# Expert weights in 1 MB loads through sixteen slots instead of 2 MB loads through eight

## The chip, the cores and the metric

The kernel runs on one core of one Trainium2 chip. The metric is the device time of one execution in microseconds (us), the median of several runs. TensorE is PE in the profile, VectorE DVE, ScalarE ACT, GpSimd POOL, SyncE SP.

## The reference: what is computed

One layer of a hybrid backbone over 256 tokens (128 context, 128 latent) of width 1024, in float32. A mixer (attention, convolution, mLSTM, gates, an output projection) comes first. What matters here is the second sub-layer, in which each token goes to 4 of 32 experts:

```python
D_MODEL = 1024
N_EXPERTS = 32
TOP_K = 4
D_EXPERT = 1024
...
    logits = (t @ lp['w_router'] + lp['b_router']).astype(jnp.float32)
    top_val, top_idx = lax.top_k(logits, TOP_K)
    gate = jax.nn.softmax(top_val, axis=-1).astype(x.dtype)
...
    def expert_block(args):
        xb, e = args
        hgu = xb @ w_gu[e] + b_gu[e]
        h_glu, h_lin = jnp.split(hgu, 2, axis=-1)
        h_glu = jnp.minimum(h_glu, SWIGLU_LIMIT)
        h_lin = jnp.clip(h_lin, -SWIGLU_LIMIT, SWIGLU_LIMIT)
        act = (h_lin + 1) * (h_glu * jax.nn.sigmoid(SWIGLU_ALPHA * h_glu))
        return act @ w_down[e] + b_down[e]
```

Each expert has 8 MB of up weights (`w_gu`, 1024 x 2048) and 4 MB of down weights (`w_down`, 1024 x 1024). All 32 experts are loaded: 402.65 million bytes, 192 loads of 2,097,152 bytes.

## The kernel before, in words

The program is written engine by engine, with semaphores by hand. SP issues every weight load, in the order of its program. First come the 38 chunks of the trunk (the mixer's weights), then the experts' chunks.

**The ring.** Expert weights go through `expert_ring`, eight slots (`EXPERT_RING`) of 128 partitions x 4096 floats (`CHUNK`), 2 MB each. An expert has six chunks (`PER_EXPERT`): four of `w_gu` (`GU_CHUNKS`), two of `w_down` (`DN_CHUNKS`). `load_expert(e, i, j)` (L325 to L333) loads chunk j of expert e into slot (6e + j) mod 8 and counts on the semaphore `expert_in[e % 2][j]`. `_experts` lays the weights out so that a chunk is one piece of memory, each partition's row 16 KB long.

**What lets SP load.** `later_expert` (L348 to L356) waits, ahead of each load, on `chunk_used`, a count that PE raises once it has read a chunk. Two chunks of the next expert (`AHEAD`, 4 MB) fit into the ring beside the six of the current one. The other four take the slots of the current expert's first chunks, so they wait for those chunks' use in that expert's *last* pass.

**Passes.** An expert works on its tokens in passes of up to 32 (`SLOTS`). An expert with more tokens has more passes, all over the same weights in the ring. A table that is computed on the chip, in `tab`, says how many; on these inputs there are 44 passes for 32 experts. PE's program for one pass is `expert_pass`: the up product chunk by chunk (L1557), with the bias of the down product (L1563) after the first chunk and the gather of the next pass's tokens (L1482) after the third; the previous pass's scatter (L1497); the turning of the activation (L1488); the down product chunk by chunk (L1589); the next pass's up bias (L1518). A wait for `expert_in` stands ahead of each chunk, and `chunk_used` is raised behind it:

```python
                for j in range(GU_CHUNKS):
                    pe.wait_ge(expert_in[e % 2][j], turn * (8 * TURN) + 16 * (e // 2 + 1))
                    for i in range(2):
                        k = 2 * j + i
...
                        for q in range(GROUPS):
                            ins = pe.matmul(up_sum(q), mo["xg"][:, k % 2, k // 2, :], up_weights(expert_slot(e, j), i, q),
                                            start=False, stop=k == KD - 1, skip_group_check=True)
                    ins.then_inc(S["chunk_used"], 1)
```

A matmul of the program stands as two in the trace, so that a chunk of `w_gu` is 16 matmuls of 128x512 there and a chunk of `w_down` 32 of 128x256; a pass has 64 of each.

Of the kernel before, what the change touches and what calls it, by code (L numbers as in the profile page):

```python
# [15 lines left out]
D = 1024  # L16
KD = D // P
# [11 lines left out]
GROUPS = P // SLOTS  # L29
QW = D // GROUPS  # L30
MAX_PASS = NE + TOK * TOPK // SLOTS
# [6 lines left out]

CHUNK = 4096
RING = 6  # L40
EXPERT_RING = 8
PER_EXPERT = 6
AHEAD = EXPERT_RING - PER_EXPERT
TURN = 4
GU_CHUNKS, DN_CHUNKS = 4, 2
MOD_GROUPS, MOD_CHUNKS = 3, 4
PROJ = ["cu", "cg", "qa", "ka", "va", "qm", "km", "vm", "om"]
EARLY = 5
# [39 lines left out]
def hybrid_layer(nc, trunk_w, w_gu, w_down, x_t, params, w_gate, b_gate, m_init, k_ctx_t, v_ctx,  # L88
                 c_init_t, rpb, w_router, b_router, b_gu, b_down,
                 y_t, k_new_t, v_new_t, c_new, n_new, m_new):  # L90
    with ExitStack() as ctx:
# [3 lines left out]
        def sem(name):  # L95
            return ctx.enter_context(nc.semaphore(name))
# [2 lines left out]

        big = sb("big", [P, RING * CHUNK + 4 * len(PROJ) * TOK])  # L100
        ring = big[:, 0:RING * CHUNK].rearrange("p (r c) -> p r c", r=RING)
        expert_ring = big[:, 0:EXPERT_RING * CHUNK]
        x = sb("x", [P, KD, TOK])
        h = sb("h", [P, KD, TOK])
        par = sb("par", [P, N_PAR])
# [108 lines left out]

        chunk_in = [sem(f"chunk_in{i}") for i in range(RING)]

        expert_in = [[sem(f"expert_in{o}_{j}") for j in range(PER_EXPERT)] for o in range(2)]
        S = {}

        def S_(names):  # L220
# [37 lines left out]
        def expert_slot(e, j):  # L258

            return (e * PER_EXPERT + j) % EXPERT_RING  # L260

        def late_bank(t):
            return bank[2 + t % 2][:, 0:TOK]
# [29 lines left out]
        def table(eng, at, lo, hi):  # L293
            return eng.value_load(tab[0:1, bass.ds(at, 1)], min_val=lo, max_val=hi)
# [5 lines left out]
        def _(sp):  # L300
# [25 lines left out]
            def load_expert(e, i, j):  # L326


                slot = expert_slot(i, j)
                w, at = (w_gu, j) if j < GU_CHUNKS else (w_down, j - GU_CHUNKS)  # L330
                sp.dma_start(expert_ring[:, slot * CHUNK:(slot + 1) * CHUNK],
                             w[bass.ds(e, 1), at, :, :].rearrange("o p n -> (o p) n")
                             ).then_inc(expert_in[i % 2][j], 16)  # L333

            for j in range(PER_EXPERT):
                sp.wait_ge(S["chunk_used"], N_TRUNK - RING + j + 1)
                load_expert(0, 0, j)
            sp.dma_start(bgu, b_gu).then_inc(S["bgu_in"], 16)  # L340
            sp.wait_ge(S["merge_read"], 3 * KD)
# [5 lines left out]

            def later_expert(e, i, begin=0):  # L348

                passes = {j < AHEAD: table(sp, e + (T_BEFORE - (j < AHEAD)), 1, MAX_PASS)  # L350
                          for j in (range(begin, PER_EXPERT, PER_EXPERT - 1) if begin < AHEAD else (begin,))}
                for j in range(begin, PER_EXPERT):

                    used = j - AHEAD + 1 - PER_EXPERT * (j >= AHEAD)
                    sp.wait_ge(S["chunk_used"], passes[j < AHEAD] * PER_EXPERT + (N_TRUNK + used))
                    load_expert(e, i, j)  # L356
# [718 lines left out]
        def _(pe):  # L1075
# [424 lines left out]

            def up_weights(slot, i, q):

                at = slot * CHUNK + i * 2 * D
                return expert_ring[:, at:at + 2 * D].rearrange("p (u n) -> p u n", u=2)[:, :, q * QW:(q + 1) * QW]

            def down_weights(slot, i, q):

                at = slot * CHUNK + i * D + q * QW
                return expert_ring[:, at:at + QW]

            def up_sum(q):
# [33 lines left out]
            def expert_pass(n, turn, e):  # L1545


                pe.wait_ge(S["xg_ready"], n + 1)
                for j in range(GU_CHUNKS):
                    pe.wait_ge(expert_in[e % 2][j], turn * (8 * TURN) + 16 * (e // 2 + 1))  # L1550
                    for i in range(2):
                        k = 2 * j + i
                        if k == 1:

                            pe.wait_ge(S["y_kept"], n + 1)
                        for q in range(GROUPS):
                            ins = pe.matmul(up_sum(q), mo["xg"][:, k % 2, k // 2, :], up_weights(expert_slot(e, j), i, q),  # L1557
                                            start=False, stop=k == KD - 1, skip_group_check=True)
                    ins.then_inc(S["chunk_used"], 1)

                    if j == 0:
                        for q in range(GROUPS):
                            ins = pe.matmul(bank[7][q * SLOTS:(q + 1) * SLOTS, 0:QW], mo["esel"],  # L1563
                                            bdn[:, q * QW:(q + 1) * QW], start=True, stop=False)
                        ins.then_inc(S["biased"], 1)
                    if j == 2:
                        gather(n + 1)
                pe.wait_ge(S["gath_kept"], n + 2)
                turn2(4, QW, mo["gath"], "xg_turned")
# [9 lines left out]

                pe.wait_ge(S["actt_kept"], n + 1)  # L1580
                for j in range(DN_CHUNKS):
                    pe.wait_ge(expert_in[e % 2][GU_CHUNKS + j], turn * (8 * TURN) + 16 * (e // 2 + 1))
                    for i in range(4):
                        k = 4 * j + i
                        if k == KD - 1:

                            pe.wait_ge(S["esel_ready"], n + 2)
                        for q in range(GROUPS):
                            ins = pe.matmul(bank[7][q * SLOTS:(q + 1) * SLOTS, 0:QW], mo["actt"][:, k % 2, k // 2, :],  # L1589
                                            down_weights(expert_slot(e, GU_CHUNKS + j), i, q),  # L1590
                                            start=False, stop=k == KD - 1)
                    ins.then_inc(S["chunk_used"], 1)
# [122 lines left out]
```

## Time and profile before

| what | value |
|---|---|
| median of three runs | 1341.3 us (1338.13 to 1344.09) |
| the profiled execution's own time | 1339.44 us |
| its span in the trace | 1337.7 us |
| PE busy with matmuls | 1130.8 us, 85% of the span |
| bytes moved by DMA | 475.68 MB, 356 GB/s over the span |
| mean granted clock of TensorE | 0.945 of full speed |
| loads of expert weights | 192 of 2,048 KB (128 `w_gu`, 64 `w_down`) |

The profiled execution is 1.86 us under the median, and its span is 1.7 us under its own time. The experts' first pass begins at 401 us of the span and the last load of weights lands at 1319 us. The DMA rate in a slice is the sum over the core's 16 DMA engines; a DMA share near 1.00 means that all sixteen are moving data all the time. A busy PE is not PE at its peak: ends of matmuls are modelled.

### The profile page before, as it was taken

What the parts mean: (1) busy time and instruction counts of PE and PEld (TensorE: products, weight loads), DVE (VectorE), ACT (ScalarE), POOL (GpSimd) and SP (SyncE); (2) the same over time, 40 slices, a digit from 0 to 9 for tenths busy, and PEclk for the clock granted to TensorE, in tenths of its full rate; (3) what the DMA queues carried; (4) which work ended last, traced back from release to release, by engine and by line L of the source; (5) the groups of instructions that cost most, each with busy time, mean ns of one, the idle gap of its engine ahead of it and who ended that gap; (6) DMA issues with size and microseconds to landing.
All of it is one profiled execution on the core that took longest, in us unless ns stands there. A gap on an engine that the chain in (4) does not pass through costs nothing.

```text
span 1337.7 us, 25232 instructions
## 1 busy us (share of the span) xinstructions
PE 1130.8 (85%) x10226; PEld 581.3 (43%) x10227; DVE 282.0 (21%) x861; ACT 263.8 (20%) x568; POOL 6.3 (0%) x24
## 2 busy tenths in 40 slices
PE   6999999999999968986897797866696688879785
PEld 4777887788863312332332233222232232323232
DVE  2298234420341100111111011010010011111013
ACT  2221135311031211211122121111121121112121
POOL 1000000000000000000000000000000000000000
PEclk9999999999979998998999899888898899989998
DMA  9998331343458999999999999999999999999994
GB/s 397 423 377 350 126 126 64 119 153 126 167 222 362 391 428 395 391 431 427 429 410 430 427 429 429 427 429 429 428 429 429 428 428 429 426 428 428 428 428 201
DMA packets 35341, 475.68 MB, mean 356 GB/s; under 512 B 3884, under 2 KB 5292, under 8 KB 6478
## 3 DMA queue, kind: packets, MB, share of 16 engines
q1 hardware_dynamic: 33328, 472.88, 84.6%
q10 hardware_dynamic: 1982, 2.36, 0.5%
q8 instruction: 23, 0.38, 0.1%
q14 instruction: 8, 0.07, 0.0%
HBM read 473.13 MB, written 2.10 MB: 355 GB/s over the span
## 4 chain that ended last, share of the span: by engine, by line
PE 50%; DMA 40%; DVE 5%; issue 2%; ACT 2%; DVEq 1%; SPq 0%
DMA big<-in_w_down 25%; DMA big<-in_w_gu 15%; PE bank L1557 14%; PE bank L1091 12%; PE bank L1589 6%; PE bank L1304 3%; PE bank L1105 2%; PE bank L1518 2%; DVE big L776 2%; PE bank L1482 2%; ACT h L408 1%; PE bank L1563 1%; PE bank L1150 1%; PE bank L1488 1%; PE bank L1081 1%
## 5 line engine op out<-in xcount | busy, mean ns | idle before, releaser
L1557 PE MATMUL bank<-big,h 128*32 128x512 f32 x2816 | 373.3, 659 | 104.3 <-DMA big<-in_w_gu 100.7
L1557 PEld LDWEIGHTS bank<-big,h 128*32 128x32 f32 x2816 | 83.4, 115 | 333.3 <-issue 181.3
L1589 PE MATMUL bank<-big,h 128*32 128x256 f32 x2816 | 172.3, 394 | 57.0 <-DMA big<-in_w_down 48.3
L1091 PE MATMUL bank<-h,big 128*128 128x256 f32 x832 | 187.6, 383 | 0.0
L408 ACT ACTIVATE side<-bank 128x256 f32<-128x256 f32 (+1 forms) x140 | 54.7, 392 | 603.1 <-PE bank L1482 388.5
L1091 PEld LDWEIGHTS bank<-h,big 128*128 128x128 f32 x832 | 157.1, 191 | 25.2 <-issue 3.2
L1589 PEld LDWEIGHTS bank<-big,h 128*32 128x32 f32 x2816 | 89.3, 113 | 128.3 <-DMA big<-in_w_down 52.0
L992 DVE TENSOR_SCALAR side<-iota,work 128x32 f32 (+1 forms) x90 | 17.4, 239 | 445.3 <-issue 445.3
L408 ACT ACT_TABLE_LOAD x68 | 87.2, 1283 | 5.9 <-PE bank L1340 1.7
L1052 DVE TENSOR_SCALAR h<-bank 128x256 f32<-128x256 f32 x44 | 18.7, 425 | 308.3 <-PE bank L1557 308.3
L408 ACT ACTIVATE big<-bank,par 128x256 f32<-128x256 f32 x60 | 26.8, 474 | 169.3 <-PE bank L1091 157.1
L1497 PE MATMUL bank<-side 32*128 32x256 f32 x720 | 52.5, 406 | 0.0
L1482 PE MATMUL bank<-side 128*32 128x256 f32 x720 | 51.3, 406 | 0.5 <-ACT side L408 0.5
L1518 PE MATMUL bank<-merged,side 32*32 32x512 f32 x360 | 49.5, 620 | 0.0
L776 DVE SCALAR_TENSOR_TENSOR big<-side,par,big 128x256 f32<-128x256 f32 x120 | 47.6, 479 | 0.0
L1482 PEld LDWEIGHTS bank<-side 128*32 128x32 f32 x720 | 25.4, 121 | 43.0 <-issue 35.6
L408 ACT ACTIVATE h<-bank 128x256 f32<-128x256 f32 x89 | 33.4, 375 | 52.9 <-PE bank L1488 52.9
L1304 PE MATMUL bank<-big 128*128 128x256 f32 x192 | 42.5, 380 | 0.0
L408 ACT ACTIVATE h<-h 128x256 f32<-128x256 f32 x44 | 18.3, 417 | 111.9 <-DVE h L1052 111.9
L1304 PEld LDWEIGHTS bank<-big 128*128 128x128 f32 x192 | 36.2, 190 | 5.3 <-issue 0.4
L1497 PEld LDWEIGHTS bank<-side 32*128 32x128 f32 x720 | 33.3, 189 | 10.0 <-issue 8.0
L1488 PE MATMUL bank<-ident,h 128*128 128x128 f32 x88 | 19.3, 301 | 19.0 <-DVE h L1058 18.9
(242 smaller groups left out, 671.1 us busy)
## 6 DMA issues: line engine op xcount, KB each, us to landing
big<-in_w_gu SPq DMA_DIRECT2D x128, 2048.0 KB, 22.3
big<-in_w_down SPq DMA_DIRECT2D x64, 2048.0 KB, 27.2
big<-in_trunk_w SPq DMA_DIRECT2D x32, 2048.0 KB, 13.2
x<-in_x_t SPq DMA_DIRECT2D x1, 1024.0 KB, 4.8
out_y_t<-x ACTq DMA_DIRECT2D x4, 256.0 KB, 2.1
cinit<-in_c_init_t SPq DMA_DIRECT2D x1, 516.0 KB, 30.6
abias<-in_rpb SPq DMA_DIRECT2D x1, 512.0 KB, 32.0
out_c_new<-abias ACTq DMA_DIRECT2D x1, 512.0 KB
```

Of the source, the lines that this page charges most:

```text
L408: return act.activation(out, in_, f, **kw)
L776: dve.scalar_tensor_tensor(accs[b], conv_in(b, w), tap, accs[b], ALU.mult, ALU.add).then_inc(S["conv_step"], 1)
L1052: dve.tensor_scalar(mo["glu"], bank[5][:, 0:QW], LIMIT, None, ALU.min).then_inc(S["glu_ready"], 1)
L1091: ins = pe.matmul(to, w[:, k, b * P:(b + 1) * P], src[:, k, :], start=k == 0, stop=k == KD - 1)
L1105: ins = pe.matmul(to, w[:, k, b * P:(b + 1) * P], h[:, k, :], start=k + b % 2 == 0, stop=k == KD - 1, skip_group_check=True)
L1304: ins = pe.matmul(unit_bank(u), w[:, k, b * P:(b + 1) * P], branch_out[BRANCHES[u // 8]][:, k, :], start=k == 0, stop=k == 3)
L1482: ins = pe.matmul(bank[4][q * SLOTS:(q + 1) * SLOTS, 0:QW], mo["sel"][:, s, :], mo["h_tok"][:, s, q * QW:(q + 1) * QW], start=s == 0, stop ...
L1488: ins = pe.transpose(bank[to][:, at + c * P:at + (c + 1) * P], src[:, c * P:(c + 1) * P], ident[:, :])
L1497: out.append(pe.matmul(bank[q][:, c * TOK:(c + 1) * TOK], mo["y"][rows_q, c * P:(c + 1) * P], mo["selt"][rows_q, :], start=False, stop=Fal ...
L1518: pe.matmul(up_sum(q), mo["esel"], bgu.rearrange("e (u n) -> e u n", u=2)[:, :, q * QW:(q + 1) * QW], start=True, stop=False, skip_group_c ...
L1557: ins = pe.matmul(up_sum(q), mo["xg"][:, k % 2, k // 2, :], up_weights(expert_slot(e, j), i, q), start=False, stop=k == KD - 1, skip_group ...
L1589: ins = pe.matmul(bank[7][q * SLOTS:(q + 1) * SLOTS, 0:QW], mo["actt"][:, k % 2, k // 2, :], down_weights(expert_slot(e, GU_CHUNKS + j), i ...
```

## The change

A load of expert weights becomes 128 partitions x 2048 floats (`EXPERT_CHUNK`), 1 MB with rows of 8 KB, and the ring has sixteen slots in the same 16 MB. An expert has twelve chunks, eight up and four down; four of the next expert fit beside them, which is 4 MB as before. Each slot has a semaphore of its own instead of one for each pair of (parity of the expert, chunk). PE waits before, and raises `chunk_used` behind, each 1 MB. The trunk's loads stay as they are.

```diff
-EXPERT_RING = 8
-PER_EXPERT = 6
+EXPERT_CHUNK = 2048
+EXPERT_RING = 16
+PER_EXPERT = 12
 AHEAD = EXPERT_RING - PER_EXPERT
 TURN = 4
-GU_CHUNKS, DN_CHUNKS = 4, 2
+GU_CHUNKS, DN_CHUNKS = 8, 4
...
-        expert_in = [[sem(f"expert_in{o}_{j}") for j in range(PER_EXPERT)] for o in range(2)]
+        expert_in = [sem(f"expert_in{i}") for i in range(EXPERT_RING)]
...
+        def expert_arrived(eng, turn, e, j):
+
+            uses = TURN * PER_EXPERT // EXPERT_RING
+            eng.wait_ge(expert_in[expert_slot(e, j)],
+                        turn * (16 * uses) + 16 * ((e * PER_EXPERT + j) // EXPERT_RING + 1))
...
-                sp.dma_start(expert_ring[:, slot * CHUNK:(slot + 1) * CHUNK],
+                sp.dma_start(expert_ring[:, slot * EXPERT_CHUNK:(slot + 1) * EXPERT_CHUNK],
                              w[bass.ds(e, 1), at, :, :].rearrange("o p n -> (o p) n")
-                             ).then_inc(expert_in[i % 2][j], 16)
+                             ).then_inc(expert_in[slot], 16)
...
             for j in range(PER_EXPERT):
-                sp.wait_ge(S["chunk_used"], N_TRUNK - RING + j + 1)
+                sp.wait_ge(S["chunk_used"], N_TRUNK - RING + j // 2 + 1)
                 load_expert(0, 0, j)
...
-                for j in range(GU_CHUNKS):
-                    pe.wait_ge(expert_in[e % 2][j], turn * (8 * TURN) + 16 * (e // 2 + 1))
-                    for i in range(2):
-                        k = 2 * j + i
-                        if k == 1:
-
-                            pe.wait_ge(S["y_kept"], n + 1)
-                        for q in range(GROUPS):
-                            ins = pe.matmul(up_sum(q), mo["xg"][:, k % 2, k // 2, :], up_weights(expert_slot(e, j), i, q),
-                                            start=False, stop=k == KD - 1, skip_group_check=True)
+                for k in range(KD):
+                    if k == 1:
+
+                        pe.wait_ge(S["y_kept"], n + 1)
+                    expert_arrived(pe, turn, e, k)
+                    for q in range(GROUPS):
+                        ins = pe.matmul(up_sum(q), mo["xg"][:, k % 2, k // 2, :], up_weights(expert_slot(e, k), 0, q),
+                                        start=False, stop=k == KD - 1, skip_group_check=True)
                     ins.then_inc(S["chunk_used"], 1)
...
                 for j in range(DN_CHUNKS):
-                    pe.wait_ge(expert_in[e % 2][GU_CHUNKS + j], turn * (8 * TURN) + 16 * (e // 2 + 1))
-                    for i in range(4):
-                        k = 4 * j + i
+                    expert_arrived(pe, turn, e, GU_CHUNKS + j)
+                    for i in range(2):
+                        k = 2 * j + i
```

On PE, at the start of a pass of the first of the four experts in a turn, the rows before are these (`chunk_used` is raised by the last matmul of the eight that belong to one wait; `expert_in0_1` is chunk 1 of an even expert):

```order
L1557 MATMUL bank<-big,h 32x512 [waits expert_in0_0]
L1557 MATMUL bank<-big,h 32x512 x3
L1557 MATMUL bank<-big,h 32x512 [waits y_kept]
L1557 MATMUL bank<-big,h 32x512 x3
L1563 MATMUL bank<-abias,side 32x256 x4
L1557 MATMUL bank<-big,h 32x512 [waits expert_in0_1]
L1557 MATMUL bank<-big,h 32x512 x7
L1557 MATMUL bank<-big,h 32x512 [waits expert_in0_2]
L1557 MATMUL bank<-big,h 32x512 x7
```

and with the change these (`expert_in3` is slot 3):

```order
L1562 MATMUL bank<-big,h 32x512 [waits expert_in0]
L1562 MATMUL bank<-big,h 32x512 x3
L1562 MATMUL bank<-big,h 32x512 [waits expert_in1,y_kept]
L1562 MATMUL bank<-big,h 32x512 x3
L1568 MATMUL bank<-abias,side 32x256 x4
L1562 MATMUL bank<-big,h 32x512 [waits expert_in2]
L1562 MATMUL bank<-big,h 32x512 x3
L1562 MATMUL bank<-big,h 32x512 [waits expert_in3]
L1562 MATMUL bank<-big,h 32x512 x3
L1562 MATMUL bank<-big,h 32x512 [waits expert_in4]
L1562 MATMUL bank<-big,h 32x512 x3
```

The matmuls and their order are the same; the waits for weights stand ahead of every four instead of every eight, so that a slot is given back after four. In the down product, at the end of the same pass, the rows before are

```order
L1589 MATMUL bank<-big,h 32x256 [waits expert_in0_4,actt_kept]
L1589 MATMUL bank<-big,h 32x256 x15
L1589 MATMUL bank<-big,h 32x256 [waits expert_in0_5]
L1589 MATMUL bank<-big,h 32x256 x11
L1589 MATMUL bank<-big,h 32x256 [waits esel_ready]
L1589 MATMUL bank<-big,h 32x256 x3
L1518 MATMUL bank<-merged,side 32x512 x4
```

and with the change

```order
L1594 MATMUL bank<-big,h 32x256 [waits expert_in8,actt_kept]
L1594 MATMUL bank<-big,h 32x256 x7
L1594 MATMUL bank<-big,h 32x256 [waits expert_in9]
L1594 MATMUL bank<-big,h 32x256 x7
L1594 MATMUL bank<-big,h 32x256 [waits expert_in10]
L1594 MATMUL bank<-big,h 32x256 x7
L1594 MATMUL bank<-big,h 32x256 [waits expert_in11]
L1594 MATMUL bank<-big,h 32x256 x3
L1594 MATMUL bank<-big,h 32x256 [waits esel_ready]
L1594 MATMUL bank<-big,h 32x256 x3
L1525 MATMUL bank<-merged,side 32x512 x4
```

where the last chunk's arrival lets go eight matmuls of the program instead of sixteen. On SP, for the loads of the last 6 MB of expert 2 (rows of 128x4096 are 2 MB, of 128x2048 1 MB), there stands before

```order
L331 DMA big<-in_w_gu 128x4096 [waits chunk_used]
L355 REGISTER_ALU
L331 DMA big<-in_w_down 128x4096 [waits chunk_used]
L355 REGISTER_ALU
L331 DMA big<-in_w_down 128x4096 [waits chunk_used]
```

and with the change

```order
L338 DMA big<-in_w_gu 128x2048 [waits chunk_used]
L362 REGISTER_ALU
L338 DMA big<-in_w_gu 128x2048 [waits chunk_used]
L362 REGISTER_ALU
L338 DMA big<-in_w_down 128x2048 [waits chunk_used]
L362 REGISTER_ALU
L338 DMA big<-in_w_down 128x2048 [waits chunk_used]
L362 REGISTER_ALU
L338 DMA big<-in_w_down 128x2048 [waits chunk_used]
L362 REGISTER_ALU
L338 DMA big<-in_w_down 128x2048 [waits chunk_used]
```

so that each load still has one register operation and one wait of its own, and there are twice as many.

## Rows read from the trace of the kernel before

**Rows 1.** The page: DMA share and rate in 40 slices; DMA issues.

```profile
DMA  9998331343458999999999999999999999999994
GB/s 397 423 377 350 126 126 64 119 153 126 167 222 362 391 428 395 391 431 427 429 410 430 427 429 429 427 429 429 428 429 429 428 428 429 426 428 428 428 428 201
...
big<-in_w_gu SPq DMA_DIRECT2D x128, 2048.0 KB, 22.3
...
x<-in_x_t SPq DMA_DIRECT2D x1, 1024.0 KB, 4.8
```

**Rows 2.** Windows: busy time by engine, PE's granted clock, DMA share, GB/s.

```profile
720.00:1300.00 580.00, 456.19 (x4886) 166.72 (x4882) 68.80 (x243) 97.40 (x216) 0.00 (x0) 0.93 1.01 428
...
434.00:440.00 6.00, 6.00 (x64) 1.53 (x60) 0.46 (x3) 1.88 (x3) 0.00 (x0) 1.00 0.69 235
524.00:528.00 4.00, 4.00 (x24) 0.80 (x24) 0.00 (x0) 0.36 (x2) 0.00 (x0) 0.50 0.81 344
528.00:532.00 4.00, 4.00 (x44) 1.11 (x40) 0.46 (x3) 0.00 (x0) 0.00 (x0) 0.98 0.76 250
556.00:564.00 8.00, 8.00 (x88) 2.31 (x84) 0.46 (x3) 1.88 (x3) 0.00 (x0) 1.00 0.73 264
676.00:684.00 8.00, 8.00 (x88) 2.44 (x88) 0.46 (x3) 1.88 (x3) 0.00 (x0) 1.00 0.90 344
```

**Rows 3.** DMA queues over 900 to 1000 us: packets, MB, share of sixteen engines.

```profile
DMA packets 2950, 42.85 MB, mean 428 GB/s; under 512 B 335, under 2 KB 335, under 8 KB 335
...
q1 hardware_dynamic: 2950, 42.85, 100.7%
```

**Rows 4.** The same over 2.9 to 4.9 us, where only x's rows move.

```profile
q1 hardware_dynamic: 104, 0.85, 100.9%
```

**Rows 5.** Windows inside the load of x.

```profile
3.00:4.00 1.00, 0.00 (x0) 0.00 (x0) 0.00 (x0) 0.00 (x0) 0.81 (x4) 1.00 1.03 434
4.00:5.00 1.00, 0.00 (x0) 0.00 (x0) 0.00 (x0) 0.00 (x0) 0.85 (x2) 1.00 0.97 410
```

**Rows 6.** Chain that ended last, 435 to 444 us: start, duration, what.

```profile
435.28 1.85 PE bank L1557 x16
...
437.70 3.57 PE bank L1557 x32
...
442.13 1.76 PE bank L1557 x16
```

**Rows 7.** The same chain, 484 to 560 us.

```profile
484.14 35.82 DMA big<-in_w_down
...
520.01 2.41 PE bank L1589 x32
522.42 1.86 PE bank L1518 x8
524.28 3.57 PE bank L1557 x16
...
558.28 1.85 PE bank L1557 x16
```

**Rows 8.** The same chain, 606 to 679 us.

```profile
606.60 35.50 DMA big<-in_w_down
...
642.14 1.93 PE bank L1589 x32
...
677.18 1.85 PE bank L1557 x16
```

**Rows 9.** The same chain, the last load of weights.

```profile
1288.04 30.94 DMA big<-in_w_down
...
1319.02 1.93 PE bank L1589 x32
```

**Rows 10.** SP's timeline at the start: start, duration of the issue, line.

```profile
7.07 3.28 SPq L313 DMA_DIRECT2D side<-in_v_ctx  x1
10.40 4.18 SPq L314 DMA_DIRECT2D cinit<-in_c_init_t  x1
```

More of the change, by code:

```diff
@@ L101, in hybrid_layer @@
         ring = big[:, 0:RING * CHUNK].rearrange("p (r c) -> p r c", r=RING)
-        expert_ring = big[:, 0:EXPERT_RING * CHUNK]
+        expert_ring = big[:, 0:EXPERT_RING * EXPERT_CHUNK]
         x = sb("x", [P, KD, TOK])
@@ L348, in later_expert @@
             def later_expert(e, i, begin=0):
-                passes = {j < AHEAD: table(sp, e + (T_BEFORE - (j < AHEAD)), 1, MAX_PASS)
-                          for j in (range(begin, PER_EXPERT, PER_EXPERT - 1) if begin < AHEAD else (begin,))}
+                passes = {early: table(sp, e + (T_BEFORE - early), 1, MAX_PASS)
+                          for early in ((True, False) if begin < AHEAD else (False,))}
                 for j in range(begin, PER_EXPERT):
@@ L1501, in up_weights @@
             def up_weights(slot, i, q):
-                at = slot * CHUNK + i * 2 * D
+                at = slot * EXPERT_CHUNK + i * 2 * D
                 return expert_ring[:, at:at + 2 * D].rearrange("p (u n) -> p u n", u=2)[:, :, q * QW:(q + 1) * QW]
             def down_weights(slot, i, q):
-                at = slot * CHUNK + i * D + q * QW
+                at = slot * EXPERT_CHUNK + i * D + q * QW
                 return expert_ring[:, at:at + QW]
@@ L1548, in expert_pass @@
                 pe.wait_ge(S["xg_ready"], n + 1)
-                for j in range(GU_CHUNKS):
-                    pe.wait_ge(expert_in[e % 2][j], turn * (8 * TURN) + 16 * (e // 2 + 1))
-                    for i in range(2):
-                        k = 2 * j + i
-                        if k == 1:
-                            pe.wait_ge(S["y_kept"], n + 1)
-                        for q in range(GROUPS):
-                            ins = pe.matmul(up_sum(q), mo["xg"][:, k % 2, k // 2, :], up_weights(expert_slot(e, j), i, q),
-                                            start=False, stop=k == KD - 1, skip_group_check=True)
+                for k in range(KD):
[5 more added lines that the diff above has]
+                                        start=False, stop=k == KD - 1, skip_group_check=True)
                     ins.then_inc(S["chunk_used"], 1)
-                    if j == 0:
+                    if k == 1:
                         for q in range(GROUPS):
@@ L1565, in expert_pass @@
                         ins.then_inc(S["biased"], 1)
-                    if j == 2:
+                    if k == 5:
                         gather(n + 1)
```

## The prediction

> **What bounds the kernel now.** I read the page first. From the experts' first pass on, the DMA line goes to 9 and stays there, at 427 to 431 GB/s in most slices, while PE is at 6 to 8 [rows 1]. One window over 580 us of the experts confirms it: DMA share 1.01 at 428 GB/s, PE busy 456 of 580 us [rows 2]. So the stream of weights sets the pace, not PE: twelve megabytes of an expert take 12,582,912 / 428,000 = 29.4 us, and two passes of PE without a wait take 34.0 us (524.28 to 558.28 us), 17 us each [rows 7].
>
> The chain of waits says where this is not so. It is a row of long DMA pieces, from the moment at which SP may issue a load to its landing (35.82 us, 35.50 us, 30.94 us), and between them come stretches of PE in which an expert with several passes holds its slots [rows 7 to 9]. In these the DMA queue may run dry: the 4 MB of the next expert that fit beside the current one last 9.8 us, and the next slot comes free only in the last pass. The reader should see this in the windows where the DMA share falls while PE is 100% busy: 0.69 at 434 to 440, 0.81 and 0.76 at 524 to 532, 0.73 at 556 to 564, 0.90 at 676 to 684 [rows 2]. That is 6 x 0.31 = 1.9, 4 x 0.19 + 4 x 0.24 = 1.7, 8 x 0.27 = 2.2 and 8 x 0.10 = 0.8 us of idle DMA, 6.6 us in all. After 720 us there is none. So the change can win at these places and at the very end, and it can win or lose in how fast the queue moves bytes.
>
> **Gain: slots come back one quarter-product earlier.** I follow the path from one place that decides to the next.
>
> 1. At 437.14 us (435.28 + 1.85) PE gives back the first 2 MB of the two-pass expert and the dry queue restarts [rows 6]. From the first pass at 401 us to here the chain holds PE's passes and their hand-overs alone, so this moment doesn't depend on DMA. With the change the slot comes free after 8 of the 16 traced matmuls: 1.85 / 2 = 0.93 us earlier. Everything that is bound by DMA up to the landing at 519.96 us moves by **-0.93 us**.
> 2. From that landing to the restart at 558.28 + 1.85 = 560.13 us PE sets the time: 2.41 us of down product behind the landing, two passes and the first chunk of the next [rows 7]. Behind the last landing there are now 16 traced matmuls instead of 32, -1.20 us, and the release comes after 8 instead of 16, -0.93 us. The queue is still dry when it comes: the 1.7 us of idle at 524 us go away (the release there moves by 1.20 + 1.78 us), the queue then runs dry that much sooner, and 1.7 + 2.2 us of idle are more than 2.13 us. So the restart moves by **-2.13 us**.
> 3. From 642.10 us to the restart at 679.03 us the same arithmetic would give 0.97 + 0.93 = 1.9 us [rows 8], but only 0.8 us of idle are there to take away: **-0.80 us**.
> 4. The last load lands at 1318.98 us (1288.04 + 30.94), and 1.93 us of down product follow it [rows 9]. With half of it behind the last landing: **-0.96 us**.
>
> Together -4.8 us. What follows the last chunk (scatter, norm, stores) isn't touched.
>
> **Cost: rows of 8 KB.** A load's rows shrink from 16 KB to 8 KB, so the engines move twice as many packets. The trace has one load of just the new form, `x` with 128 x 2048 floats [rows 1]. Over 2.9 to 4.9 us nothing else moves: 104 packets in 16 x 2.0 us x 1.009, or 310.5 ns each [rows 4]. In the experts, 2950 - 335 = 2615 packets of 16 KB take 16 x 100 us x 1.007, or 616.1 ns each, the small ones with them [rows 3]. Two of the new are 620.9 ns: +0.8%. The stretches bound by DMA are 437 to 520 and 560 to 1319 us, 842 us: **+6.7 us**. From below this cost may be nothing: shares above 1.00 show that packets overlap, so that a longer packet need not mean a longer spacing. From above I take the two whole microseconds inside the load of `x`, 434 and 410 GB/s, mean 422 [rows 5], 1.4% under 428: +11.8 us. I take the count, because it has a duration for each packet and no edges.
>
> The Trainium skill (DMA: Bandwidth & Descriptors, Bandwidth, "Why small descriptors are slow") gives a fixed overhead of about 3 bus cycles a packet beside 32 bytes a cycle; an estimate by it is 2 x (256 + 3) against 512 + 3 cycles, +0.6%, some 5 us on the same 842 us. The trace's 0.8% is close to it, and the sum goes by the trace.
>
> **Parts that I cost at nothing.** PE has six more waits a pass. At a chunk boundary inside the up product 32 matmuls take 3.57 us, where 16 alone take 1.76 us [rows 6]: 0.05 us for the wait between them. Four more of these a pass, in the two passes before step 1 and the two of step 2, are at most 0.8 us; elsewhere PE waits for DMA anyway. I take 0, because matmul ends are modelled and 0.05 us is within that. SP has twice the loads to issue, behind which nothing waits but the next load, and PE for it. Its issue blocks when many loads are queued: 3.28 and 4.18 us for the twelfth and thirteenth of the program [rows 10]. With up to sixteen loads in flight it may block again, but then there are many megabytes in the queue, and a 1 MB load is 2.45 us of moving. Cover gone, a block costs only if it outlasts them.
>
> **Sum.** -4.8 + 6.7 = +1.9 us, on the profiled execution 1339.4 -> 1341.3 us, and on the median of 1341.3 us, which lies 1.9 us higher, **1343 us**. What a measurement of this kernel can tell from no change is about 0.5%, 6.7 us. So this is no change. With the ends of the cost, 0 and +11.8 (+12.6 with PE's waits), the sum runs from -4.8 to +7.8: 1336.5 to 1349.
>
> **Rivals.**
> - *Slower: the queue moves 8 KB rows clearly worse.* Place: all 842 us. It decides from (6.7 + 4.8) / 842 = 1.4% on. For it: the second microsecond of [rows 5], 410 GB/s, 4% under 428, and that `x` is one load on an idle memory, where the experts stream for 900 us. Against it: 310.5 ns a packet. At 2% it costs 16.8 us and gives 1341.3 + 16.8 - 4.8 = 1353 us. Chance 0.17.
> - *Faster: rows of 8 KB cost nothing and PE is kept warm.* At 524 to 528 us the granted clock was 0.50 (1.2 GHz), and 2.41 + 1.86 + 3.57 us stand in the chain [rows 2, 7] for what takes 1.93 us for L1589 and 1.85 us for L1557 at 1.00 [rows 6, 8]. PE had waited for a 2 MB load before it. With loads of half the size the gaps are shorter. If the clock stays up there, the PE stretch of step 2 shrinks by a further 0.5 + 0.9 (half of 1.86) + 1.7 = 3.1 us; of the 5.2 us in all, the 3.9 us of idle at 524 and 556 us bound what the path gains. So -0.93 - 3.9 - 0.80 - 0.96 = -6.6 us, 1334.7 us, just at the bound of what can be told. For it: the shorter gaps. Against it: two conditions at once. Chance 0.10.
> - *Each load pays its own start.* The load of `x` took 4.8 us from issue to landing [rows 1], 2.35 us more than its 2.45 us of moving. If that were paid for every load, the 172 more loads in the 842 us would cost 404 us: 1745 us. Against it: 2 MB loads would then run at 2.097 / 7.25 = 289 GB/s, and the windows have 428 [rows 2]; what is queued hides the start. The Trainium skill (DMA: Bandwidth & Descriptors, "Measured") has this rule, 341 GB/s for a transfer of 1 MB alone and 425 for 16 MB, and asks for large transfers; the trace's queue is never alone. Chance 0.02.
> - *Nothing happens*, because the DMA stream sets all and the idle is refilled elsewhere: 1341 us. This lies inside the forecast, whose chance is 0.71 (1336.5 to 1348).
>
> **Chances.** Faster by over 0.5% 0.10 (under 1334.6 us), within 0.5% 0.71, slower 0.19 (the first and third rival). The range that leaves out no more than 2 in 10 is 1335 to 1350 us.
>
> **What would show it.** In the changed kernel's profile: DMA issues of 1024 KB, 256 and 128 of them; about 616 to 621 ns for two packets of the experts' DMA view, and 424 to 426 GB/s in the long window instead of 428; the DMA share at 434 to 440 and 556 to 564 us still below 1.00, that at 524 to 532 and 676 to 684 us near it; the last landing followed by 16 matmuls of L1594, about 0.97 us. The last landing at 1316 to 1323 us means that the sum holds. Wrong would be a long window at 420 GB/s or less (slower rival), at 428 with the landing before 1313 us (faster rival), or dips of the DMA share after 720 us, which would mean that SP or the queue holds loads back.

## The result: 0.6% slower

The changed kernel takes 1346.3 us (median of 7 runs, 1344.2 to 1349.0), the kernel before 1339.6 us in the runs beside it (median of 7, 1333.5 to 1344.1). The ratio is 1.0062, with a 95% interval of 1.0042 to 1.0082. That is +8.3 us; the two medians themselves are 6.6 us apart, and I go by the ratio. A second measurement of the changed kernel gave 1.0078 (1.0061 to 1.0096). The predicted 1343 us lay 3 us under the measured time, which is inside the range of 1335 to 1350 us. As a change, +1.9 us was forecast. I gave 0.71 to a time within 0.5%: 1346.3 us lies inside the bounds that I wrote for it (1336.5 to 1348 us, around a median of 1341.3 us that came out at 1339.6 with more runs), but the ratio lies over 0.5%, to which I gave 0.19. The interval of the first measurement reaches down to 1.0042, that of the second doesn't reach 1.005.

The profiled execution took 1344.2 us, span 1342.5 us, against 1339.4 and 1337.7 us before. The page of the changed kernel, DMA share and rate in 40 slices, and the issues:

```profile
DMA  9998331334459999999999999999999999999994
GB/s 397 424 397 323 125 126 63 141 130 148 160 206 379 414 421 422 422 422 422 422 422 422 422 422 422 422 422 422 422 422 422 422 422 422 422 422 422 420 421 198
...
big<-in_w_gu SPq DMA_DIRECT2D x256, 1024.0 KB, 22.4
big<-in_w_down SPq DMA_DIRECT2D x128, 1024.0 KB, 25.8
```

The reader should see the second line beside that of [rows 1]. Before, the slices in the experts read 427 to 431 GB/s with dips to 391, 395 and 410; now they read 422 in nearly every slice, without the dips. The change made the stream smoother and slower. In the windows of [rows 2]:

```profile
434.00:440.00 6.00, 6.00 (x64) 1.72 (x64) 0.46 (x3) 0.99 (x2) 0.00 (x0) 1.00 0.75 276
524.00:528.00 4.00, 4.00 (x52) 1.44 (x46) 0.46 (x3) 0.39 (x1) 0.00 (x0) 1.00 1.00 418
528.00:532.00 4.00, 3.32 (x34) 1.47 (x26) 1.61 (x4) 1.08 (x4) 0.00 (x0) 1.00 1.01 422
556.00:564.00 8.00, 7.42 (x82) 3.02 (x74) 2.06 (x7) 1.36 (x5) 0.00 (x0) 1.00 1.01 421
676.00:684.00 8.00, 7.27 (x86) 3.10 (x82) 2.55 (x9) 1.73 (x5) 0.00 (x0) 1.00 1.02 424
720.00:1300.00 580.00, 468.35 (x4740) 154.75 (x4741) 66.78 (x236) 94.36 (x210) 0.00 (x0) 0.90 1.01 422
```

The DMA share at 524 to 532, 556 to 564 and 676 to 684 us is now 1.00 to 1.02: the idle there is gone. At 434 to 440 us a part is left. The long window reads 422 GB/s instead of 428 at the same share of 1.01. PE's granted clock was 1.00 at 524 to 528 us, where it was 0.50 before. The DMA queues over 900 to 1000 us, as in [rows 3]:

```profile
DMA packets 5793, 42.19 MB, mean 422 GB/s; under 512 B 643, under 2 KB 643, under 8 KB 643
...
q1 hardware_dynamic: 5793, 42.19, 101.3%
```

5793 - 643 = 5150 packets of 8 KB took 16 x 100 us x 1.013, 314.7 ns each. Two are 629.4 ns, against 616.1 for one of 16 KB before: +2.2% in duration, +1.4% in rate, since the share above 1 (packets that overlap) rose as well, from 100.7 to 101.3%.

The chain of waits has the same places as in [rows 6 to 9]. One thing in it is new. The page's shares by engine, before and then with the change:

```profile
PE 50%; DMA 40%; DVE 5%; issue 2%; ACT 2%; DVEq 1%; SPq 0%
...
PE 49%; DMA 29%; SPq 10%; DVE 6%; issue 3%; ACT 2%; DVEq 1%
```

10% of the chain is now SP, held in the issue of a load. It took the place of DMA pieces, and all sixteen engines were busy meanwhile (share 1.01), so this alone doesn't say that it costs time; e4 tests it. The chain's pieces (start, duration, what), up to the first restart and the landing after it:

```profile
400.34 3.33 PE bank L1562 x16
...
434.02 1.85 PE bank L1562 x16
...
491.78 26.77 DMA big<-in_w_down
...
518.59 1.07 PE bank L1594 x16
```

The first product of the third pass behind that landing, whose first half gives back the slot that restarted the queue before, and the next landing:

```profile
552.75 1.85 PE bank L1562 x16
...
611.13 26.78 DMA big<-in_w_down
```

And the end:

```profile
1297.26 26.53 DMA big<-in_w_down
...
1323.83 1.07 PE bank L1594 x16
...
1328.82 5.12 PE bank L1088 x16
```

The last of these is the sum of squares of the norm behind the experts. In the kernel before it is this one:

```profile
1324.89 4.25 PE bank L1081 x16
```

The landings are at 518.55 us (491.78 + 26.77; 519.96 before), 637.90 us (642.10 before) and 1323.79 us (1318.98 before). So the changed kernel leads by 1.4 us, then by 4.2 us, and then loses 9.0 us in the rest, 685.9 us from landing to landing instead of 676.9. Of the first lead, 0.8 us is a first pass that began at 400.34 us instead of 401.12. Behind the last landing 16 matmuls take 1.07 us where 32 took 1.93, but both executions end 18.7 us after the landing: the sum of squares took 5.12 us instead of 4.25 us for its 16 matmuls, at a granted clock of 0.73 over 1328.8 to 1334.0 us instead of 1.00.

### The profile page after: what moved, and what is told of

Read it like the earlier page. It is cut to its first block, busy times and chain, and to the rows that moved or that the text cites. A ratio compares the mean times of both kernels' runs of the same rounds, so it can differ in the third digit from the quotient of the medians.

```text
span 1342.5 us, 26001 instructions
## 1 busy us (share of the span) xinstructions
PE 1149.9 (86%) x10226; PEld 570.7 (43%) x10227; DVE 282.1 (21%) x861; ACT 263.9 (20%) x568; POOL 6.3 (0%) x24
## 4 chain that ended last, share of the span: by engine, by line
PE 49%; DMA 29%; SPq 10%; DVE 6%; issue 3%; ACT 2%; DVEq 1%
DMA big<-in_w_down 21%; PE bank L1562 14%; PE bank L1098 12%; SPq L338 10%; DMA big<-in_w_gu 8%; PE bank L1594 6%; PE bank L1311 3%; PE bank L1525 2%; PE bank L1112 2%; DVE big L783 2%; ACT h L415 2%; PE bank L1489 2%; PE bank L1568 1%; PE bank L1495 1%; DVE h L1063 1%
## 5 line engine op out<-in xcount | busy, mean ns | idle before, releaser
L1562 PE MATMUL bank<-big,h 128*32 128x512 f32 x2816 | 379.2, 653 | 87.7 <-DMA big<-in_w_gu 84.1
L1594 PE MATMUL bank<-big,h 128*32 128x256 f32 x2816 | 177.7, 393 | 59.6 <-DMA big<-in_w_down 47.6
L1562 PEld LDWEIGHTS bank<-big,h 128*32 128x32 f32 x2816 | 77.4, 114 | 338.2 <-DMA big<-in_w_gu 167.5
L1594 PEld LDWEIGHTS bank<-big,h 128*32 128x32 f32 x2816 | 83.7, 111 | 139.6 <-DMA big<-in_w_down 71.5
L1059 DVE TENSOR_SCALAR h<-bank 128x256 f32<-128x256 f32 x44 | 18.7, 425 | 296.4 <-PE bank L1562 296.4
L1525 PE MATMUL bank<-merged,side 32*32 32x512 f32 x360 | 55.6, 691 | 0.0
```

The costliest lines, as they stand in the source:

```text
L1525: pe.matmul(up_sum(q), mo["esel"], bgu.rearrange("e (u n) -> e u n", u=2)[:, :, q * QW:(q + 1) * QW], start=True, stop=False, skip_group_c ...
```

## The experiments

Theory 1: a packet has a fixed cost, and rows of 8 KB make twice as many packets. Theory 2: a load has a cost of its own (its completion), and there are twice as many loads. Theory 3: SP's issue is blocked, and this costs rate. It was blocked indeed; SP's instructions at L338 (min/median/max, ns):

```profile
L338 SPq DMA_DIRECT2D big<-in_w_gu x256: 327/333/4937, 304.4 to 1293.0; - x128
...
L338 SPq DMA_DIRECT2D big<-in_w_down x128: 327/1314/5106, 363.4 to 1297.3; - x128
```

Before, the same instruction took 0.33 us in the median. Theory 4: it matters where the rows lie in memory. Each kernel computes the whole output.

### e1: 2 MB loads with rows of 8 KB

```diff
-                sp.dma_start(expert_ring[:, slot * CHUNK:(slot + 1) * CHUNK],
-                             w[bass.ds(e, 1), at, :, :].rearrange("o p n -> (o p) n")
+                sp.dma_start(expert_ring[:, slot * CHUNK:(slot + 1) * CHUNK].rearrange("p (c n) -> p c n", c=PIECES),
+                             w[bass.ds(e, 1), at, :, :, :].rearrange("o c p n -> p (o c) n")
```

> The kernel before, with its 192 loads of 2 MB in eight slots, but each load moves two rows of 8 KB per partition instead of one of 16 KB (the weights lie in memory as in the changed kernel). Theory 1 (the size of the rows costs the rate): the long window 720 to 1300 us shows 422 GB/s as in the changed kernel, not 428, the last weights land some 12 us later than before and the time is about 1352 us, ratio 1.009, since the gain from the finer slots is missing. Theory 2 (each load costs something of its own, and there are twice as many) and theory 3 (SP's issue is blocked because more than about eleven loads are queued): 428 GB/s and ratio 1.000.

Measured: ratio 1.0112 (1.0061 to 1.0163), 1352.7 us. The windows:

```profile
524.00:528.00 4.00, 4.00 (x49) 1.33 (x38) 0.02 (x1) 0.38 (x1) 0.00 (x0) 1.00 1.02 426
556.00:564.00 8.00, 7.27 (x94) 3.34 (x90) 2.12 (x7) 1.73 (x5) 0.00 (x0) 1.00 1.01 426
980.00:1300.00 320.00, 257.63 (x2836) 95.52 (x2828) 40.32 (x141) 55.81 (x126) 0.00 (x0) 0.95 1.01 422
```

422 GB/s over the last 320 us, with 192 loads. (Over 720 to 1300 us it is 420 GB/s; there are short dips before 980 us in which the queue ran dry, 1.8 us in all.) That is the changed kernel's rate at half its number of loads, so theory 2 is out: twice the loads cost nothing that shows.

SP's issues are blocked in this kernel too, though its ring holds eight loads, as before the change, where the longest issue was 0.72 us:

```profile
L332 SPq DMA_DIRECT2D big<-in_w_gu x128: 367/377/6837, 303.1 to 1289.1; - x128
```

So it isn't the number of loads that holds SP. The expectation took it that SP wouldn't be held here; since it was, e1 leaves theory 3 open beside theory 1, and e4 decides between them.

Another thing can be read here. This kernel returns slots every 2 MB, as before, and yet had next to no idle DMA between 516 and 564 us; its clock was 1.00 there. Its experts began 4 us earlier than before (397.16 us instead of 401.12), so its restart has to be looked for earlier too. The landing and the product behind it, at a granted clock of 1.00:

```profile
483.02 33.35 DMA big<-in_w_down
...
516.42 1.93 PE bank L1590 x32
```

The first 2 MB of the third pass start at 551.43 us and take 1.85 us. From the landing at 516.37 us to the restart at 553.28 us are 36.9 us, against 40.17 us before (519.96 to 560.13). The clock alone gave back 3.3 us, with loads of 2 MB. What was left of the idle is a share of 0.87 at 553 to 556 us, 0.4 us.

### e2: 2 MB loads with rows of 4 KB

As e1 with `PIECES = 4`.

> The same with four rows of 4 KB per partition and load. Theory 1, a fixed cost for each packet: a 2 MB load has 32 packets per engine instead of 8 and loses three times what 8 KB rows lose, 1.5% x 3 = 4.5%, so about 409 GB/s and a time of about 1380 us. Theory 2: 428 GB/s.

Measured: 1375.8 us (one run).

```profile
980.00:1300.00 320.00, 240.14 (x2656) 88.76 (x2660) 36.52 (x129) 53.05 (x117) 0.00 (x0) 0.96 1.03 410
```

410 GB/s, as theory 1 said (409).

### e3: 1 MB loads with rows of 16 KB

```diff
+                for p in (0, P // 2):
+                    sp.dma_start(expert_ring[p:p + P // 2, slot * CHUNK:(slot + 1) * CHUNK],
+                                 w[bass.ds(e, 1), at, p:p + P // 2, :].rearrange("o p n -> (o p) n")
```

> The kernel before, but each 2 MB load is issued as two loads of 64 partitions x 16 KB, 384 loads of 1 MB with rows of 16 KB; slots, waits for use and order stay. Theory 1: 428 GB/s and ratio 1.000. Theory 2: 422 GB/s and ratio about 1.009. Theory 3: up to sixteen loads are queued again, so SP blocks as in the changed kernel, and the rate is 422 GB/s. A fourth possibility is that 64 partitions feed the engines differently; then the rate is lower than both.

Measured: ratio 1.6668 (1.6588 to 1.6749), 2235.7 us: the fourth possibility, and far beyond it. DMA queues over 900 to 1000 us:

```profile
DMA packets 1628, 21.30 MB, mean 213 GB/s; under 512 B 328, under 2 KB 328, under 8 KB 328
...
q1 hardware_dynamic: 1628, 21.30, 100.6%
```

All sixteen engines are busy all the time and move half as much: 1628 - 328 = 1300 packets of 16 KB take 1238 ns each instead of 616. Why they do isn't shown. So this kernel can't tell the theories apart. The rest of the edit makes PE wait for both halves.

### e4: the changed kernel with at most eight loads queued

```diff
+                    g = e * PER_EXPERT + j - IN_FLIGHT
+                    expert_arrived(sp, g // PER_EXPERT // TURN, g // PER_EXPERT % TURN, g % PER_EXPERT)
                     load_expert(e, i, j)
...
-            with sp.Fori(1, NE // TURN) as turn:
+            for turn in range(1, NE // TURN):
```

> The changed kernel, but SP also waits, ahead of each later load, until the load eight before it has landed, so that at most 8 MB are queued; SP's loop over turns is unrolled. Theory 3 (the blocked queue costs the rate): back to 428 GB/s, ratio about 0.997. Theories 1 and 2: 422 GB/s and a time like the changed kernel's, 1346 us, ratio 1.005, with SP's issues of 0.33 us instead of up to 5 us; 8 MB in flight are 19 us of moving, enough not to run dry.

Measured: ratio 1.0100 (1.0068 to 1.0132), 1353.7 us. SP's issues and two windows:

```profile
L339 SPq DMA_DIRECT2D big<-in_w_gu x256: 327/328/572, 304.3 to 1299.2; - x128
```

```profile
850.00:1080.00 230.00, 168.27 (x1604) 50.39 (x1596) 20.86 (x75) 31.12 (x68) 0.00 (x0) 0.89 1.01 422
1080.00:1110.00 30.00, 26.57 (x309) 10.62 (x309) 4.64 (x15) 6.83 (x15) 0.00 (x0) 0.96 1.00 415
```

The blocked issues are gone (572 ns at most) and the rate in an undisturbed stretch is still 422 GB/s: theory 3 is out, and theory 1 is left. The kernel is slower than forecast by 0.5%, and over 720 to 1300 us its rate is 419 GB/s; I see short losses such as the 415 GB/s at 1080 to 1110 us, and haven't settled what makes them. In its execution the last load landed at 1328.84 us, 5 us later than the changed kernel's, and the norm's matmuls took 6.31 us instead of 5.12.

### e5: the changed kernel with the old layout in memory

```diff
-                             w[bass.ds(e, 1), at, :, :].rearrange("o p n -> (o p) n")
+                             w[bass.ds(e, 1), at // 2, :, (at % 2) * EXPERT_CHUNK:(at % 2 + 1) * EXPERT_CHUNK
+                               ].rearrange("o p n -> (o p) n")
```

> The changed kernel, but the weights lie in memory as before: a 1 MB load takes one half of each 16 KB row, so its 8 KB rows are 16 KB apart. Theories 1 to 3: 422 GB/s as in the changed kernel, about 1345 us. Theory 4 (it is where the rows lie in memory, not their size): a rate other than 422 GB/s.

Measured: 1347.9 us (one run).

```profile
720.00:1300.00 580.00, 471.94 (x4754) 155.81 (x4750) 67.03 (x236) 94.09 (x210) 0.00 (x0) 0.89 1.01 422
```

422 GB/s with rows 16 KB apart, so theory 4 is out.

### e6: the changed kernel with slots returned in pairs

```diff
-                    ins.then_inc(S["chunk_used"], 1)
+                    if k % 2:
+                        ins.then_inc(S["chunk_used"], 2)
```

and the same with `j % 2` in the down product.

> The changed kernel, but PE gives slots back in pairs, after every 2 MB as before (the waits for arrival stay at 1 MB). If the idle DMA that the changed kernel lost came from the earlier return of slots, about 0.9 us at each restart and less idle at 524 and 556 us, then it is back in part: DMA share below 1.00 at 434 to 440 and at 556 to 564 us, last landing 1 to 4 us later than in the changed kernel, ratio to the kernel before 1.006 to 1.010. Rival: the clock of TensorE alone took the idle away; then the last landing stays at 1324 us.

Measured: ratio 1.0104 (1.0073 to 1.0135), 1353.2 us.

```profile
434.00:440.00 6.00, 6.00 (x63) 1.71 (x64) 0.46 (x3) 0.99 (x2) 0.00 (x0) 1.00 0.70 265
524.00:528.00 4.00, 4.00 (x36) 0.80 (x32) 0.00 (x0) 0.00 (x0) 0.00 (x0) 0.72 0.87 338
528.00:532.00 4.00, 4.00 (x52) 1.46 (x48) 0.46 (x3) 0.38 (x1) 0.00 (x0) 1.00 0.91 373
556.00:564.00 8.00, 8.00 (x88) 2.40 (x84) 0.46 (x3) 2.03 (x4) 0.00 (x0) 1.00 0.79 300
```

The idle DMA is back at 524, 528 and 556 us. The last load landed at 1328.3 us, 4.5 us after the changed kernel's; 1 to 4 us was expected. This execution also had the clock at 0.72 at 524 to 528 us, so the two causes are mixed in this row. e1 is the other corner: late return, clock 1.00, almost no idle. Either is enough to cover the gap at 524 us.

A figure that leaves out when the experts began separates them better: the time from the first pass to the last landing. It is 923.5, 924.7 and 924.2 us in the traces with early return (the changed kernel, e9, e5), and 928.1 and 928.0 us in those with late return (e1, whose clock was 1.00 at 524 us, and e6); e4, with early return but at most eight loads in flight, has 928.5. So the earlier return of slots is worth 3 to 5 us at rows of 8 KB, from one execution each.

### e7: 4 MB loads with rows of 32 KB

```diff
-EXPERT_CHUNK = 2048
-EXPERT_RING = 16
-PER_EXPERT = 12
+EXPERT_CHUNK = 8192
+EXPERT_RING = 4
+PER_EXPERT = 3
...
-GU_CHUNKS, DN_CHUNKS = 8, 4
+GU_CHUNKS, DN_CHUNKS = 2, 1
```

> The other direction: 96 loads of 4 MB with rows of 32 KB in four slots, three chunks an expert, one of the next beside them (4 MB as before). Theory 1 with a fixed cost for each packet: half the packets of before give back half of what 8 KB rows cost, 0.75%, so 431 to 432 GB/s, 6 us over the experts; but slots come back after 32 matmuls of the trace instead of 16, so that there is more idle DMA at the places with several passes (1.9 us at 437, twice that at 560 and at 679 us) and 1.9 us more behind the last landing. Sum about +2 to +4 us, ratio 1.002. Rival: the rate stays at 428 GB/s since 16 KB rows already fill the engines; then about +8 us, ratio 1.006.

Measured: ratio 1.0215 (1.0188 to 1.0243), 1368.4 us.

```profile
528.00:532.00 4.00, 4.00 (x44) 0.99 (x40) 0.00 (x0) 1.55 (x3) 0.00 (x0) 1.00 0.38 164
850.00:980.00 130.00, 95.98 (x888) 33.29 (x882) 12.74 (x45) 18.04 (x40) 0.00 (x0) 0.82 1.00 432
720.00:1300.00 580.00, 460.20 (x4708) 168.83 (x4704) 66.29 (x234) 91.90 (x205) 0.00 (x0) 0.87 0.98 418
```

```profile
1310.89 30.79 DMA big<-in_w_down
...
1341.81 5.07 PE bank L1596 x64
```

Where the queue is full the rate is 432 GB/s, as theory 1 said (other full stretches of this trace, of 45 to 100 us, have 430 to 435). But the time is far from my +2 to +4 us: the rate over the long window is only 418, which is 14 us over its 580, with idle after 720 us too. Behind each landing there are now 64 matmuls of down product (5.07 us at the end) and 32 of up product before a slot comes back, which by this count is about the 9.8 us that the 4 MB of the next expert last. My estimate counted only the places that were idle before, and overlooked that the margin elsewhere was used up.

### e8 to e11: mixed sizes

PE returns slots after each 1 MB, and the slots are those of the changed kernel, but a load may cover several. `LOADS` names each load's first unit and size within an expert's twelve units of 1 MB. A load of several units has a row that much longer (8, 16 or 32 KB); a smaller one takes part of such a row, as in e5.

```diff
+LOADS = {0: 2, 2: 2, 4: 1, 5: 1, 6: 2, 8: 2, 10: 1, 11: 1}
...
-                sp.dma_start(expert_ring[:, slot * EXPERT_CHUNK:(slot + 1) * EXPERT_CHUNK],
+                sp.dma_start(expert_ring[:, slot * EXPERT_CHUNK:(slot + LOADS[j]) * EXPERT_CHUNK],
```

> A version between the two: 1 MB units, slots and PE's return of slots after each 1 MB as in the changed kernel, but 2 MB loads with 16 KB rows for all units except four of an expert's twelve: the third quarter-pair of the up weights (the first to take a freed slot after a queue that ran dry) and the last two units of the down weights (the last to land) are loaded 1 MB at a time. If a fixed cost of 9.4 ns for each packet and the earlier return of slots are all there is: 16 more packets for each engine and expert than before instead of 48, so 426 GB/s in the long window, +4 us over the experts; idle DMA like the changed kernel's, -7 us; 0.9 us less behind the last landing. Sum -4 us, ratio 0.997, some 9 us under the changed kernel. Rival (the saved idle was due to a luckier clock of TensorE, not to the slots): ratio 1.003.

Measured: ratio 0.9995 (0.9978 to 1.0012), 1337.2 us.

```profile
524.00:528.00 4.00, 4.00 (x40) 0.88 (x36) 0.42 (x3) 0.00 (x0) 0.00 (x0) 0.88 0.97 412
...
556.00:564.00 8.00, 8.00 (x88) 2.33 (x80) 0.46 (x3) 0.91 (x3) 0.00 (x0) 1.00 0.86 332
...
720.00:1300.00 580.00, 458.77 (x4870) 163.16 (x4866) 68.79 (x243) 96.99 (x215) 0.00 (x0) 0.92 1.01 426
```

426 GB/s as forecast, and 0.8% under the changed kernel by the ratios, on the same chip (1346.4 us, below), but no gain on the kernel before that can be told: 4 us less was expected. Some idle at 556 us is back in this execution (0.86). The end is no longer the stream's alone: the chain's last landing is at 1307.42 us, 29.0 us before the end, and from there on it holds PE's products, at a granted clock of 0.66 over 1310 to 1315 us. The norm's matmuls took 5.59 us where they took 4.25 before.

> The changed kernel again, on the same chip as the version between the two, so that they can be compared: 422 GB/s, ratio to the kernel before 1.004 to 1.009.

Measured: ratio 1.0078 (1.0061 to 1.0096), 1346.4 us. Its execution has the share at 1.00 and 1.01 over 524 to 532 and 556 to 564 us again, and 422 GB/s. The last landing is at 1323.46 us, as in the first trace, but the span ends 20.2 us behind it instead of 18.7, since the clock was 0.54 over 1328 to 1335 us:

```profile
1328.50 6.68 PE bank L1088 x16
```

e10 has `LOADS = {0: 4, 4: 1, 5: 1, 6: 2, 8: 2, 10: 1, 11: 1}`:

> The version between the two, with the first four units of each expert (4 MB, rows of 32 KB, which go into the four slots of the next expert) as one load; the rest as there. By 9.4 ns a packet: 8 packets fewer for each engine and expert than in the version between the two, so 427 GB/s and 2 us less, ratio 0.998 to the kernel before. Rival: the 4 MB load needs four returned slots at once, so that the queue runs dry at experts with several passes, as with 4 MB loads throughout; then the DMA share falls below 1.00 after 720 us and the ratio is above 1.003.

Measured: ratio 0.9973 (0.9957 to 0.9989), 1335.9 us.

```profile
524.00:528.00 4.00, 4.00 (x39) 0.89 (x35) 0.38 (x3) 0.00 (x0) 0.00 (x0) 0.82 0.86 369
...
556.00:564.00 8.00, 8.00 (x88) 2.35 (x80) 0.46 (x3) 0.92 (x3) 0.00 (x0) 1.00 0.82 317
...
720.00:1300.00 580.00, 451.98 (x4836) 162.42 (x4832) 67.32 (x238) 96.23 (x213) 0.00 (x0) 0.89 1.01 427
```

427 GB/s. By the interval this one is 0.3% faster than the kernel before, which is less than the 0.5% that the prediction took as the least that can be told, and by the ratios about 1% faster than the changed one. The idea is that the 1 MB loads stand only where a slot is awaited or a landing is, and that one 4 MB load pays for half of their packets. e11 has `LOADS = {0: 4, 4: 2, 6: 2, 8: 2, 10: 2}`:

> The same without any 1 MB load: one of 4 MB and four of 2 MB for each expert, PE's return of slots after each 1 MB. By 9.4 ns a packet: 8 packets fewer for each engine and expert than the kernel before, 429 to 430 GB/s in the long window, -2 us; idle DMA as before, since a freed 1 MB can't be used by a 2 MB load. Ratio 0.998. Rival as for the other one.

Measured: ratio 0.9988 (0.9972 to 1.0005), 1336.0 us.

```profile
434.00:440.00 6.00, 6.00 (x69) 1.58 (x64) 0.00 (x1) 1.87 (x3) 0.00 (x0) 1.00 0.26 68
524.00:528.00 4.00, 4.00 (x24) 0.75 (x24) 0.00 (x0) 0.50 (x2) 0.00 (x0) 0.56 0.71 303
...
556.00:564.00 8.00, 8.00 (x92) 2.26 (x84) 0.46 (x3) 1.87 (x3) 0.00 (x0) 1.00 0.68 258
...
720.00:1300.00 580.00, 452.81 (x4867) 165.99 (x4859) 68.38 (x240) 96.91 (x215) 0.00 (x0) 0.91 1.00 428
```

428 GB/s, a little under the forecast, and the idle DMA of before at 524 and 556 us (0.71 and 0.68), with more than before at 434 to 440 (0.26). No difference from the kernel before that can be told, and none from e10 either: on the same chip their medians are 0.1 us apart and their intervals overlap. From the first pass to the last landing the traces have 913.1 us for e10 and 917.5 for e11, against 917.9 before, so the 1 MB loads do shorten the stream in the one execution seen; that they shorten the kernel isn't shown.

## Why the prediction was right in its mechanism and wrong in its size

**The bound** was read rightly: up to the last landing the time follows the DMA stream's rate and its idle, in e3 at 213 GB/s too. What lies behind the landing doesn't, and there the clock decides a few us.

**Cost: rows of 8 KB** is the term that was mis-sized. The sum had +6.7 us, 0.8% of 842 us (unrounded, 0.78% and 6.5 us). The long window fell from 428 to 422 GB/s, 1.4%, which on the same 842 us is 12.0 us. That is also more than the 424 to 426 GB/s and the 616 to 621 ns for two packets that I named as signs (422 and 629.4 were measured). The rows give a simple law. Time for each packet and engine is 16 x bytes / rate:

| row | kernel | GB/s where the queue is full | ns for each packet |
|---|---|---|---|
| 32 KB | e7 | 432 | 1213.6 |
| 16 KB | before | 428 | 612.5 |
| 8 KB | changed, e1, e5 | 422 | 310.6 |
| 4 KB | e2 | 410 | 159.8 |

From 4 to 32 KB that is (1213.6 - 159.8) / 28,672 B = 0.03675 ns for each byte, which leaves 9.3 ns for each packet; with these two numbers the middle rows come out at 310.4 and 611.5 ns. The row of 32 KB has loads of another size; from the other three, all measured with 2 MB loads too, the packet's own time is 8.9 ns. So it is about 9 ns.

My estimate went wrong because it put packets of `x`, 310.5 ns each in a short load [rows 4], beside packets of the long stream at 616.1 [rows 3]. In the long stream the 8 KB packets took 314.7 ns. And the count does have edges, against what the prediction says: 104 packets are 6.5 for each engine. The same 2 us of the same load of `x` in the changed kernel's trace:

```profile
q1 hardware_dynamic: 99, 0.81, 97.9%
```

These are 316.4 ns a packet, 1.9% more for a load that the change doesn't touch; priced by them, the term would have been +2.7% and 23 us. So the count couldn't tell 0.8% from 1.4%. The window inside `x`, 422 GB/s [rows 5], came out right by luck: the same two microseconds give 401 and 425 GB/s, mean 413, in the changed kernel's trace.

The Trainium skill's overhead of about 3 bus cycles a packet (DMA: Bandwidth & Descriptors, "Why small descriptors are slow") is 3.5 ns, as an estimate with the 850 MHz of the same page. It is well under the 9 ns that these runs show; the measurement decides.

**Gain.** Step 1 (-0.93 us) holds: from the first pass at 400.34 us to the restart, with the release after half of the 1.85 us at 434.02, are 34.6 us, against 36.0 before; 0.9 of this is the earlier return, and the rest a first product that took 3.33 instead of 3.64 us, and its bias. Step 2 (-2.13 us) was larger: from 518.55 to 637.90 us are 119.4 us, before 519.96 to 642.10 were 122.1, and the slower rate costs 1.1 us in the 82 us that were bound by DMA before; so the gain was 3.9 us, all the idle there was (1.7 + 2.2). The queue didn't run dry at 524 and 556 us at all, where the prediction had the DMA share at 556 to 564 us below 1.00. The extra is what the faster rival said, the clock at 1.00: from the landing to the returned slot (552.75 + 0.93 = 553.68 us) are 35.1 us instead of 40.2, 2.1 by the sum and 2.9 by the clock. But the rival's reason, shorter gaps through smaller loads, isn't borne out: e1 has loads of 2 MB and the clock at 1.00, and e6 has 1 MB arrivals and 0.72. What decides it here isn't shown. Step 3 (-0.80 us) holds: no idle is left at 676 us. Step 4 (-0.96 us) shows in the product, 1.07 instead of 1.93 us, and was eaten by the clock in the norm.

**The sum** for the profiled executions: 12.0 of cost, less 0.8 (earlier first pass), 1.4, 3.9 and 0.8 of gain, makes +5.1 us up to the last landing, where +4.8 was measured. The landing at 1323.79 us is 0.8 us past the 1316 to 1323 us that I named as the sign that the sum holds. That the time stayed inside the range is in part luck: the cost was 5.3 us too low, and against it stood 0.8 us of an earlier first pass, 0.5 us more at step 1 and 1.8 us more at step 2 than forecast. Behind the landing both kernels take 18.7 us, so the spans are 4.8 us apart. The ratio says 8.3 us. This trace is of the fastest of the seven runs; in e9's the tail is 1.5 us longer. The rest is open.

**The parts costed at nothing.** SP's blocked issues cost nothing in rate (e4). The issues of [rows 10] are the fourteenth and fifteenth of SP's program, not the twelfth and thirteenth as the prediction says; `x` and `par` had landed by then, so that at most eleven were queued ahead of the fourteenth. "What follows the last chunk isn't touched" did not hold: the norm's 16 matmuls took 4.25 us before, 5.12 us with the change, 4.25 us in e2 and 5.2 to 6.8 us in the other experiments. Whether the change does that isn't shown, as there is one trace of the kernel before. The loads' number costs nothing (e1 against the changed kernel). PE's added waits don't show: 32 matmuls across two more of them take 3.57 us as before (the chain's pieces of L1562 x32).

**The rivals.** The slower one had the right place, and its threshold of 1.4% is just what the rate fell by; the 420 GB/s that I named as its sign wasn't reached. I gave it 0.17, and leaned on 310.5 ns against it. "Each load pays its own start" did not come: 1 MB loads in a full queue run at 422 GB/s. The Trainium skill's rule beside it (DMA: Bandwidth & Descriptors, "Measured") has 341 GB/s for 1 MB, measured with loads issued from GpSimd, where these are issued from SP.

## What to carry to other kernels

When a stream of loads sets the pace, price a change of row length from a stream of that length, not from one short load. Here each packet had about 9 ns of its own from 4 to 32 KB, so 16 KB rows run 1.4% faster than 8 KB rows, whether these come in loads of 1 or of 2 MB. Small loads can be worth their packets only where something waits for a slot or for the last landing; e10 gives those places small loads and the rest large ones, and gained 0.3%, which e11 without them about did too (0.1%, not to be told from it). A count over two microseconds isn't good to 1%: look at the same load in a second trace first. And before making units larger, work out the margin at the places that are *not* idle (e7).

## What the runs showed of the hardware that I had not expected

- Loads of 64 partitions, 16 KB a row, ran at 213 GB/s with all sixteen engines busy: a packet took 1238 ns instead of 616 (e3). Issued one behind the other, the two halves of a tile cost twice what the whole costs. The cause is open.
- With 1 MB loads SP's issue took up to 4.9 and 5.1 us, and loads landed at most 28.7 us after it (median 22.8): at 422 GB/s, 28.7 us are 11.5 loads of 1 MB. So about eleven loads are in the queue when SP is held, as an estimate, where the ring could hold sixteen, and at most eleven at the program's start [rows 10]. The number of loads isn't what counts: with eight slots of 2 MB the longest issue took 0.72 us with rows of 16 KB (before) and 6.84 us with rows of 8 KB (e1), and with rows of 4 KB the median was 3.4 us (e2, `w_gu`); with sixteen loads of 64 rows it was at most 1.2 us (e3). The more rows the loads have, the fewer bytes fit; the limit itself wasn't worked out. It cost nothing in rate here: with at most eight 1 MB loads queued the longest issue was 0.57 us and the rate the same (e4).
- Behind the last landing the same 16 matmuls of the norm took 4.25 us at a granted clock of 1.00, 5.12 at 0.73 and 6.68 at 0.54, so that two executions of one kernel with the same last landing end 1.2 us apart.
